# The last half of layer two's feed-forward weights cast ahead, the sample's convolution history loaded by blocks, and the first two groups planned later with their x tiles issued first

## What was changed

The planned windows of groups 0 and 1 and the planned start of the feed-forward move later (12, 17.5 and 24 us), the windows become 10 us longer, and preparation steps of layer two are planned later. The x tiles of groups 0 and 1 are planned ahead of the other early work of their queues, and some weight loads now wait for steps of group 0. In layer two only quarters 0 and 1 of the first piece are cast on their way to SBUF; quarters 2 and 3 are cast from DRAM to DRAM in twelve transfers from the planned start of the third piece of layer one, and piece 4 loads them as bfloat16. The sample's history comes in two transfers, one for each block of 128 channels; the first no longer waits for the convolution of the group just before, and the sample's convolution does all 31 taps of block 0 and then those of block 1.

```diff
@@ -85,19 +85,22 @@
 
 PIECES = [(l_, gs_) for l_ in range(L) for gs_ in ((0, 1), (2, 3), (4, 5), (6, 7, 8))]
 NP = len(PIECES)
-
-CAST = (0, 4)
+def cast(p, q):
+
+
+    return p == 0 or (p == 4 and q < 2)
+
 
 STAGE = [180.0, 180.0, 195.0, 220.0, 180.0, 180.0, 195.0, 147.0]
-FT = [132.0]
+FT = [156.0]
 for s_ in STAGE:
     FT.append(FT[-1] + s_)
 WINDOW = {}
 
 
 def set_windows():
-    WINDOW[0] = (0.0, 80.0)
-    WINDOW[1] = (50.0, 80.0)
+    WINDOW[0] = (12.0, 90.0)
+    WINDOW[1] = (67.5, 90.0)
...
@@ -130,6 +133,9 @@
 
 
 def due(gg, f):
+    if gg == 1 and f < 0.15:
+
+        return 36.0 + f / 0.15 * 34.0
     return WINDOW[gg][0] + f * WINDOW[gg][1]
 
...
@@ -418,18 +424,19 @@
                     ins = h.matmul(ps[2][o * 64:(o + 1) * 64, b * 128:(b + 1) * 128], lhsT=lnb[l][:, hh * 64:(hh + 1) * 64],
                                    rhs=w[:, hh, :], start=True, stop=True)
                 ins.then_inc(*tick("e_prep", ("bp", l)))
-            yield 66.0
+            yield 58.0
             h.wait_ge(*at("p_sel", 1))
             claim(h, 3, "v_msk", 0)
             h.matmul(ps[3][:, 0:128], lhsT=sE[0:16, :], rhs=sE[0:16, :], start=True, stop=True).then_inc(*tick("e_prep", "msk"))
             for l in range(L):
                 for hg in range(2):
-                    yield 68.0 + 4 * l + 2 * hg
+                    yield 60.0 + 37 * l + 6 * hg
                     claim(h, 0, "a_sel", (l, hg))
                     for j in range(4):
                         ins = h.matmul(ps[0][0:8, j * 128:(j + 1) * 128], lhsT=Wm[l][0:8, hg * 4 + j, 0:8], rhs=sel[0:8, :],
...
@@ -524,6 +531,8 @@
             if g == LS:
                 for s in range(5):
                     yield due(gg, 0.5 + 0.02 * s)
+                    h.wait_ge(*at("d_gs0", l))
+                    h.wait_ge(*at("d_gs1", l))
                     h.wait_ge(*at("v_glu", gg))
...
@@ -581,7 +590,7 @@
                         if q == 0 and j == 0 and c == 0:
                             for gg, i in ptiles(p):
                                 h.wait_ge(*at("a_t2", (gg, i)))
-                        h.wait_ge(*at("d_%s1_%d" % ("w" if p in CAST else "v", j // 4), (p, q)))
...
@@ -621,7 +630,7 @@
 
                     yield due(gg - 1, 0.6)
                 else:
-                    yield (due(gg, -0.3) if gg > 1 else due(gg, 0.0) - 6.0) + i
+                    yield (due(gg, -0.3) if gg > 1 else 24.0 if gg else -8.0) + i
                 if gg > 0:
                     pg = gg - 1
...
@@ -993,25 +1002,27 @@
                                     op=ALU.mult).then_inc(*tick("v_ya", (gg, j)))
 
             def long_conv():
-                for k in range(31):
-                    for c in range(2):
-                        yield due(gg, 0.155 + 0.5 * (2 * k + c) / 62)
-                        if k == 0:
-                            if c == 0:
-                                h.wait_ge(*at("v_glu", gg))
-                                if samp:
-                                    h.wait_ge(*at("d_gs", l))
-                                elif g > 0:
-                                    h.wait_ge(*at("a_halo", gg))
-                                if gg > 0:
-                                    h.wait_ge(*at("a_th", gg - 1))
-                            ins = h.tensor_scalar(out=acc[:, c, :n], in0=gsrc(gg, c, 0), scalar1=bcw(l, 0, c), scalar2=bcb(l, c),
-                                                  op0=ALU.mult, op1=ALU.add)
-                        else:
-                            h.wait_ge(*at("v_conv", (gg, k - 1, c)))
-                            ins = h.scalar_tensor_tensor(out=acc[:, c, :n], in0=gsrc(gg, c, k), scalar=bcw(l, k, c), in1=acc[:, c, :n],
-                                                         op0=ALU.mult, op1=ALU.add)
-                        ins.then_inc(*tick("v_conv", (gg, k, c)))
+
+                order = [(k, c) for c in range(2) for k in range(31)] if samp else [(k, c) for k in range(31) for c in range(2)]
+                for no, (k, c) in enumerate(order):
+                    yield due(gg, 0.155 + 0.5 * no / 62)
+                    if k == 0:
+                        if samp:
+                            h.wait_ge(*at("d_gs%d" % c, l))
+                        if c == 0:
+                            h.wait_ge(*at("v_glu", gg))
+                            if g > 0 and not samp:
+                                h.wait_ge(*at("a_halo", gg))
+                            if gg > 0:
+                                h.wait_ge(*at("a_th", gg - 1))
+                                h.wait_ge(*at("v_yb", gg - 1))
+                        ins = h.tensor_scalar(out=acc[:, c, :n], in0=gsrc(gg, c, 0), scalar1=bcw(l, 0, c), scalar2=bcb(l, c),
+                                              op0=ALU.mult, op1=ALU.add)
+                    else:
+                        h.wait_ge(*at("v_conv", (gg, k - 1, c)))
+                        ins = h.scalar_tensor_tensor(out=acc[:, c, :n], in0=gsrc(gg, c, k), scalar=bcw(l, k, c), in1=acc[:, c, :n],
+                                                     op0=ALU.mult, op1=ALU.add)
+                    ins.then_inc(*tick("v_conv", (gg, k, c)))
             yield from side_by_side(small(), long_conv())
             yield due(gg, 0.71)
...
@@ -1106,13 +1117,13 @@
             for i in range(4):
                 load_win(h, 0, i)
             for l in range(L):
-                yield 12.0 + 30.0 * l
                 h.dma_start(out=lnb[l], in_=a_ln_b[l:l + 1, :].partition_broadcast(128)).then_inc(*tick("d_lnb%d" % l, 0, 16))
-                yield 28.0 + 30.0 * l
+            for l in range(L):
+                yield 36.0 + 36.0 * l
                 h.wait_ge(*at("d_Wm%d" % l, 0))
                 h.affine_select(out=Wm[l], in_=Wm[l], pattern=[[0, 8], [-1, 128]], compare_op=ALU.is_ge, fill=0.0, base=0,
                                 channel_multiplier=1).then_inc(*tick("p_tri", l))
-            yield 60.0
+            yield 50.0
...
@@ -1124,13 +1135,17 @@
             h.dma_start(out=Win[i][:], in_=w_in[l, :, a:b].rearrange("(k p) n -> p k n", p=128)).then_inc(*tick("d_win%d" % i, l, 16))
 
         def pool_weights(h):
-            yield 20.0
+            yield 28.0
+
+            h.wait_ge(*at("e_p", (0, "zg")))
             for hf in range(2):
                 h.dma_start(out=Wout[:, 4 * hf:4 * hf + 4, :],
                             in_=w_out[0, hf * 512:(hf + 1) * 512, :].rearrange("(k p) n -> p k n", p=128)).then_inc(*tick("d_wout", 0, 16))
-            for p in CAST:
+            for p in (0, 4):
                 l = PIECES[p][0]
                 for q in range(4):
+                    if not cast(p, q):
+                        continue
 
                     for b in range(2):
...
@@ -1167,6 +1183,17 @@
                             in_=w_in[1, :, a:b].rearrange("(k p) n -> p k n", p=128)).then_inc(*tick("d_cin", 1, 16))
             yield FT[1] + 30.0
             h.dma_start(out=wob, in_=w_out[1].rearrange("(k p) n -> p k n", p=128)).then_inc(*tick("d_cin", 0, 16))
+            for q in (2, 3):
+                for b in range(2):
+                    yield FT[2] - 30.0 + 70.0 * (2 * q - 4 + b)
+                    c0 = q * 1024 + b * 512
+                    h.dma_start(out=w1b[1, 2 * q + b].rearrange("p (k n) -> p k n", k=8),
+                                in_=w_ff1[1, :, c0:c0 + 512].rearrange("(k p) n -> p k n", p=128)).then_inc(*tick("d_cast", 1, 16))
+                    for i in (2 * b, 2 * b + 1):
+                        yield FT[2] - 5.0 + 70.0 * (2 * q - 4 + b) + 25.0 * (i % 2)
+                        r0 = q * 1024 + i * 256
+                        h.dma_start(out=w2b[1, 4 * q + i].rearrange("p (k n) -> p k n", k=2),
+                                    in_=w_ff2[1, r0:r0 + 256, :].rearrange("(k p) n -> p k n", p=128)).then_inc(*tick("d_cast", 0, 16))
 
         def pool_mixer(h, gg):
...
             for l in range(L):
-                yield 1.0 + 40 * l
+                yield 1.0 + 49 * l
+                if l == 1:
+
+                    h.wait_ge(*at("e_v", (0, 0)))
                 h.dma_start(out=Wm[l], in_=a_ws[l].rearrange("h t s -> t h s")).then_inc(*tick("d_Wm%d" % l, 0, 16))
                 o = Bp[:] if l == 0 else bpS.rearrange("p (b t) -> p b t", b=4)
                 for hh in range(8):
                     blk, h_ = hh // 2, hh % 2
                     h.dma_start(out=o[h_ * 64:(h_ + 1) * 64, blk, :], in_=a_bias[l, hh:hh + 1, :].partition_broadcast(64)).then_inc(
                         *tick("d_bias%d" % l, 0, 16))
-            yield 50.0
+            yield 51.0
             h.dma_start(out=g2r[:], in_=norm2_g[0:1, :].partition_broadcast(128)).then_inc(*tick("d_g2", 0, 16))
             for l in range(L):
...
@@ -1297,10 +1327,13 @@
                     h.wait_ge(*at("e_st", (l - 1, 5)))
                     h.wait_ge(*at("v_yc", gg - NG))
```

(65 more changed lines are left out.)

## The program it belongs to

```python
def mixer_block(h, hist_b, hist_c, spatial_fn, w_in, a_ln_g, a_ln_b, ws_tril, a_bias,
                b_conv_w, b_conv_b, b_ln_g, b_ln_b, c_conv_w, w_out):
    z = h @ w_in
    ...
    u = jax.nn.gelu(za_u)
    v = layernorm(jax.nn.gelu(za_v), a_ln_g, a_ln_b)
    ya = u * spatial_fn(v, ws_tril, a_bias)
    glu = zb_a * jax.nn.sigmoid(zb_g)
    xb = jnp.concatenate([hist_b, glu], axis=1)
    yb = causal_dwconv(xb, b_conv_w) + b_conv_b
    yb = jax.nn.silu(layernorm(yb, b_ln_g, b_ln_b))
    cx = zc_c * zc_x
    xc = jnp.concatenate([hist_c, cx], axis=1)
    yc = zc_b * causal_dwconv(xc, c_conv_w)
    y = jnp.concatenate([ya, yb, yc], axis=-1) @ w_out
...
    for l in range(DEPTH):
        ...
        hp = rmsnorm(xp, norm1_g[l])
        ...
        yp, nbp, ncp, _ = mixer_block(hp, zb, zc, spatial_prompt, *lw)
        xp = xp + yp
        hp = rmsnorm(xp, norm2_g[l])
        xp = xp + jnp.square(jax.nn.relu(hp @ w_ff1[l])) @ w_ff2[l]
        hs = rmsnorm(xs, norm1_g[l])
        ys, nbs, ncs, vs = mixer_block(hs, state_conv_b[l], state_conv_c[l], spatial_sample, *lw)
        ...
```

## The kernel as it stood

| what | value |
| --- | --- |
| time, median of 3 runs | 1718.65 us (1714.06 to 1718.89) |
| profiled execution | 1711.62 us, span 1710.0 us on its slowest core, core 4 |
| spans of the 8 cores | 1691.4 to 1710.0 us, granted clocks 0.939 to 0.955 |
| busy TensorE / VectorE / ScalarE / GpSimd | 1505.8 / 984.0 / 634.8 / 172.9 us |
| TensorE busy from 0 to 200 us, in six stretches | 8.08 + 15.11 + 11.79 + 24.12 + 25.70 + 32.80 us |
| DMA share from 500 to 600 and from 600 to 700 us | 0.52 and 0.45 |
| issue of the first x tile of group 1 (ScalarE's queue) | 64.80 us; ScalarE idle for it 8.96 us |
| load of the sample's history in layer two | issued at 1487.64 us, 12.90 us in the chain of waits |

### Its profile

How to read it: one execution, slowest core, us unless ns; L and a number is a source line. 1 busy time by engine, 2 the same in 40 slices (tenths; PEclk the granted TensorE clock), 3 DMA queues, 4 the chain that set the end, 5 groups by cost and what they waited for, 6 DMA issues and landing times.

```text
span 1710.0 us, 28559 instructions; the slowest of 8 cores (1691.4 to 1710.0 us)
## 1 busy us (share of the span) xinstructions
PE 1505.8 (88%) x8680; PEld 831.0 (49%) x8680; DVE 984.0 (58%) x2066; ACT 634.8 (37%) x1169; POOL 172.9 (10%) x329
## 2 busy tenths in 40 slices
PE   3385999999999998889999969999999988868997
PEld 2253545454545554456565525555454444434554
DVE  2747756546575766756484734867485848262222
ACT  1123443414343434433435333343435343234234
POOL 2301111110000010000001111110002000000000
PEclk9676999999999999989999989999999999878999
DMA  9954499999955425883327999784334533325332
GB/s 177 189 105 179 123 214 223 233 248 205 197 175 192 165 99 167 262 266 127 130 87 185 228 219 231 171 285 168 129 137 147 198 136 108 123 91 195 126 112 86
DMA packets 99516, 292.21 MB, mean 171 GB/s; under 512 B 8614, under 2 KB 39338, under 8 KB 90538
## 3 DMA queue, kind: packets, MB, share of 16 engines
q1 hardware_dynamic: 49242, 191.55, 32.8%
q0 software_dynamic: 36048, 47.45, 20.1%
q10 hardware_dynamic: 14080, 51.39, 9.1%
HBM read 264.87 MB, written 79.76 MB: 202 GB/s over the span
## 4 chain that ended last, share of the span: by engine, by line
PE 65%; DMA 12%; DVE 9%; issue 8%; ACT 4%; POOL 1%; DVEq 0%; SPq 0%; another core or an unknown queue 0%; ACTq 0%; POOLq 0%
PE ps L602 23%; PE ps L587 19%; PE ps L472 8%; PE ps L555 7%; DMA W<-w_ff 5%; DVE acc L1012 4%; DMA Win<-w_in 2%; PE ps L492 2%; DMA x_d<-xF 2%; DVE xs L1050 1%; PE ps L564 1%; DMA W<-w2b 1%; DMA y<-xF 1%; PE ps L465 1%; PE ps L542 1%
## 5 line engine op out<-in xcount | busy, mean ns | idle before, releaser
L602 PE MATMUL ps<-W,ab 128*128 128x512 bf16 x2176 | 509.9, 387 | 24.8 <-DMA W<-w_ff 12.0
L1012 DVE SCALAR_TENSOR_TENSOR acc<-Greg,cA,acc 128x256 f32<-128x256 f32 (+1 forms) x1080 | 447.1, 468 | 3.1 <-DVE CX L936 2.4
L602 PEld LDWEIGHTS ps<-W,ab 128*128 128x128 bf16 x2176 | 212.7, 99 | 282.2 <-issue 55.6
L842 ACT ACTIVATE ab<-ps 128x512 bf16<-128x512 f32 (+1 forms) x320 | 170.3, 533 | 416.5 <-PE ps L587 369.2
L1078 DVE TENSOR_TENSOR xF<-ps,xF 128x512 f32<-128x512 f32 x272 | 185.5, 687 | 205.1 <-PE ps L602 204.7
L587 PE MATMUL ps<-h2B,W 128*128 128x320 bf16 (+1 forms) x1536 | 265.1, 329 | 9.1 <-ACT ab L842 9.1
L472 PE MATMUL ps<-hT,Win 128*128 128x256 bf16 (+1 forms) x2016 | 236.2, 275 | 37.5 <-DMA Win<-w_in 14.0
L587 PE MATMUL ps<-h2A,W 128*128 128x512 bf16 x1024 | 247.6, 394 | 8.7 <-DMA W<-w_ff 6.2
L472 PEld LDWEIGHTS ps<-hT,Win 128*128 128x128 bf16 x2016 | 194.0, 101 | 83.6 <-issue 45.4
L587 PEld LDWEIGHTS ps<-h2B,W 128*128 128x128 bf16 x1536 | 151.3, 99 | 107.4 <-issue 13.8
L830 ACT ACTIVATE ab<-ab 128x512 bf16<-128x512 bf16 (+1 forms) x320 | 176.3, 562 | 0.0
(11 more groups left out here) (127 smaller groups left out, 980.9 us busy)
## 6 DMA issues: line engine op xcount, KB each, us to landing
W<-w1b SPq DMA_DIRECT2D x48, 1024.0 KB, 5.6
W<-w2b SPq DMA_DIRECT2D x96, 512.0 KB, 5.7
x_d<-xB SPq DMA_DIRECT2D x34, 512.0 KB, 3.0
xF<-x_d ACTq DMA_DIRECT2D x34, 512.0 KB, 6.7
W<-w_ff POOLq DMA_DIRECT2D x16, 1024.0 KB, 21.8
W<-w_ff POOLq DMA_DIRECT2D x32, 512.0 KB, 20.0
w1b<-W SPq DMA_DIRECT2D x16, 1024.0 KB, 11.4
w2b<-W SPq DMA_DIRECT2D x32, 512.0 KB, 11.0
```

What stands on the lines that cost most here:

```text
L602: ins = h.matmul(ps[b][:], lhsT=ab[:, k, t * 128:(t + 1) * 128], rhs=w2slot(p, q, k)[:, hf * 512:(hf + 1) * 512], start=k == 0, stop=k == 7)
L842: h.activation(out=ab[:, j, o:o + n], in_=ps[unit_bank(key)][:, :n], func=AF.Relu).then_inc(*tick("a_rl", key))
L1012: ins = h.scalar_tensor_tensor(out=acc[:, c, :n], in0=gsrc(gg, c, k), scalar=bcw(l, k, c), in1=acc[:, c, :n], op0=ALU.mult, op1=ALU.add)
```

## Forecast, written ahead of the run

TensorE sets the pace where both layers' work is under way (busy 97.70 us of 100), so only its idle places give time: 14 + 7 + 7 = 28 us off 1718.65, about 1690 us, between 1670 and 1708.

## Timing with the edit

The kernel now needs 1.6% more time.

The changed kernel takes 1745.18 us (median of 4, 1742.4 to 1749.49) against 1718.77 us; the ratio is 1.0162, 95% interval 1.0131 to 1.0194, so some 28 us slower where 28 us faster were forecast. The profiled execution took 1742.4 us, its slowest core (core 7) 1740.8 us.

A forecast was written before the change was run, and what follows sets the result against it.

The forecast's parts named there:

- The start: First 200 us: issuing group 1's x tiles first and moving layer two's preparation later cuts TensorE's waits; 14 us gained.
- The cast pieces of layer two: 1000 to 1100 us: casting the last two quarters earlier and reloading them cuts TensorE's w_ff load waits; 7 us gained.
- The DMA share is about a half: Claim that the last two quarters are cast DRAM to DRAM earlier, where the DMA share is about a half.
- The strongest way to the other side: Group 0 planned 12 us later and casts in GpSimd's queue hold TensorE longer; about 1730 us, chance of slower 0.06.
- The sample: Layer two: block 0 loaded once its half is free, its convolution covering block 1, cuts history waits; 7 us gained.
- The price of such a step: Sample's convolution: 62 steps now depend each on the one before, an estimated 0.1 to 0.2 us more each.
- gives nothing: Layer one's sample: no such wait for the history there, so no gain counted.

## Looking back

### Why the prediction was wrong

**The main cause.** Two parts of the change each slow the kernel, and together they make 24 of the 28 us. With both put back, and the new plan and loads kept, the kernel stands at 1.0021 of the time before (0.9998 to 1.0044) in place of 1.0162 (1.0131 to 1.0194). One is the order of the sample's taps: put alone into the kernel before it costs 1.14%, about 20 us. The other is the cast of weights from DRAM to DRAM, whose last transfers run at the border of the two layers: taking it out of the changed kernel gives 12 us back, and with the taps in turn it costs 19 us, or 16 us with one load moved ahead of it. From the third piece's last quarter in layer one to the fourth piece's second, the stretch at the border of the layers, they cover each other in part: there the order of the taps costs 9.9 us, the cast 17.2 us and both together 15.8 us.

**The start, forecast to gain 14 us.** The mechanism was right: the wait of TensorE for group 1's scaled x fell from 15.6 to 3.4 us at the longest. Its size at the end was wrong. The first feed-forward matmul came only 2.9 us earlier, as TensorE then waited for group 0's and group 1's convolution instead (17.6 us in two waits in the first 200 us on core 7, 10.1 us in one before), and by the next piece the gain was gone. In between, TensorE's waits for the casts of the first piece's weights came to 7.8 us on average over six cores against 5.8 before, and to 9.8 us with the plan and the loads alone. The step that failed was to credit a removed wait to the end before asking what the next step waits for. With the new plan, the earlier x tiles, the later weight loads and the split history load left alone the kernel gained nothing (1.0021). Which step of the change lengthens the waits for these weights, and so gives the 3 us back by 362 us, was not isolated.

**The cast pieces of layer two, forecast to gain 7 us.** Layer two's first piece became 2.7 us shorter; in the two kernels without any cast ahead it became 2.0 us shorter with the taps in turn and 0.9 us longer with the taps by block. The waits for weights were put near the border of the cast and the reloaded quarters; on core 7 before, 1.73 us of the 16.4 us lay in the last two quarters, and the longest waits, up to 4.9 us, in the second, which is still cast. These stayed: 19.7 us in all on core 7, and 17.2 to 21.0 us over the eight cores against 14.8 to 20.4 before. That the place of a wait was not looked up is one failed step.

**"The DMA share is about a half" where the casts run.** This is the step that cost most. The share was read from 500 to 700 us, but the twelve transfers were issued until about 800 us, and the border of the layers lies in between, where the kernel before had a DMA share of 0.95 from 690 to 720 us and 0.91 from 720 to 750 us (core 1). What the casts do there is clearest with the sample's taps in turn, core 1, with the casts and without: three small stores took SyncE 19.52 us to issue instead of 5.53, a 512 KB load of norm gains landed 18.7 us after its issue instead of 7.5, and TensorE waited 16.1 us for it instead of 1.6 (2.5 to 16.5 us over six cores).

In the changed kernel TensorE is held there by other waits: it is idle 22.9 us of the stretch instead of 11.1, of which 7.8 us come from the slower convolution and a step among its taps and 3.7 us from activations of ScalarE that stand behind the store and reload of x. With one quarter cast ahead and all of it done before the border, the kernel stood at 1.0009 (0.9973 to 1.0044). Loading the gains earlier moved the wait to the store and reload of x, and the stretch lost 16.4 us instead of 17.2, so it is not the place of that load in its queue; that the engines' capacity is what is short is read from their share of 0.97, with the casts taking 23.6% of the engines' time from 700 to 770 us, and was not tested by itself.

The Trainium skill, in "DMA: Bandwidth & Descriptors", section "Issuing engines are not separate DMA queues", says that transfers begun by the scalar, sync or gpsimd engine run on the same 16 DMA engines and interleave. The trace agrees: with casts that GpSimd issues, SyncE's load of the norm gains takes 18.7 us instead of 7.5.

The strongest way to the other side, as the prediction named it, had the casts beside the running reloads and the later plan of group 0 as causes and about 1730 us as its time. It was right about the casts; the later plan cost nothing that can be measured (1.0021, 0.9998 to 1.0044), and the order of the taps was missing from it.

**The sample, forecast to gain 7 us in layer two and nothing in layer one.** With the sample's taps by block, each waits for the one just before it. The price of such a step was well estimated, 0.1 to 0.2 us more, measured 0.45 against 0.26 us. Two steps after it failed. First, the gain that it was set against did not come: the first block's load was taken to be issued once its half of the buffer is free, but SyncE takes its work in order, and it stood behind a weight reload that waited for TensorE. It was issued at 1502.57 us, 1.1 us ahead of the second block, and took 15.13 us, so VectorE waited 21.3 us, before 20.3 us. Second, layer one was booked as "gives nothing" when only its wait for the history was absent; its taps slow down as well, and its convolution, 9.5 us longer, lies on the path. With the taps by block put alone into the kernel before, the two sample stretches lost 8.7 and 6.2 us, and the kernel 1.14%.

The Trainium skill, in "VectorE: DVE Perf Modes", section "The DRAIN you can't avoid", states that the next VectorE operation does not start until the pipe has emptied. The same section of the Trainium skill adds that an operation which is not held starts earlier. The traces agree with both: one tap takes 0.35 us, and taps that wait for the one two places back start every 0.26 us, so they overlap, while taps that wait for the one just before them start every 0.45 us. From a measurement of copies the section of the Trainium skill says that the semaphore costs nothing extra. Here every tap has one in either order, and what costs 0.19 us a step is how near the instruction lies that is waited for.

What stays open: the sample's stretch of layer two gains about 4 us when the taps are in turn and no second cost is there, and which part of the plan or the split load does that was not tried; and whether the border is short of DMA time because of the casts' size and kind (they read twice what they write, in packets of 1.3 KB on average against 4.7 KB in queue 1) or because of their number was not separated; the kernel with one quarter cast ahead changed the number and the place together.

### What to carry to other kernels

When two accumulators take turns, each instruction's wait is covered by the other; putting one whole chain after the other lays the wait bare, here 0.19 us a step and 9.5 us over the 62 steps of a layer, and it must be counted wherever the code runs and not only where the gain was seen. A transfer "moved to where the DMA engines are half free" must be checked against the share in every stretch that it can reach, up to its last issue. And a load is only as early as the in-order queue that issues it: look at what stands before it there.

### What the runs showed of the hardware that was not expected

- A VectorE step of 128x128 float32 takes 0.45 us from start to start when it waits for the instruction just before it, and 0.26 us when it waits for the one two places back (7.17 and 4.29 us for sixteen; one alone takes 0.35 us).
- With the DMA engines 0.97 busy, issuing is slow as well: SyncE took 19.52 us for three stores of 96 KB each at the border with casts (14.1 to 21.7 us over six cores), and 5.53 us without (5.3 to 9.0 us).
- A cast from float32 in DRAM to bfloat16 in DRAM takes more of the DMA engines than its size tells: 23.6% of their time from 700 to 770 us for 2.10 MB written, 11.2% for each MB, against 4.7% for each MB in queue 1 (core 1; 9.9 to 11.6% against 4.6 to 5.2% on three others).
